# Attention turned by VectorE and memory instead of TensorE, in a deeper pipeline

### What is the reference?

```python
h = rms_norm(x, norm1_g); z = h @ w_in            # 256 x 6656
rq, rk, rv, rg, mq, mk, mv, gr, gm = split(z)
# retention, 4 heads, q and k of 128, v of 256; decay is lower triangular
ret = ((rq @ rk.T) * decay) @ rv                  # per head
ret = group_rms(ret) * silu(rg);  y_ret = ret @ w_ret_o
# attention, 8 heads of 64
p = softmax(mq @ mk.T * 64**-0.5 - slope * distance)   # causal
y_moba = (p @ mv) @ w_moba_o
x = x + (sigmoid(gr + b_r) * y_ret + sigmoid(gm + b_m) * y_moba) @ w_out
x = x + square(relu(rms_norm(x, norm2_g) @ w_up)) @ w_down
out = rms_norm(x, normf_g)
```

### Which lines change?

The transposes against the identity and the identity itself go. The probabilities are scaled on ScalarE, turned in 32x32 blocks on VectorE, stored scattered to a buffer in memory and loaded back; the normed retention output likewise. The decayed retention scores and the retention values are split into a high part and a remainder, and their product becomes three products in the split format. All attention work of TensorE stands in one place behind each even unit from 12 to 26, with the steps of a pair spread over five such places. Turns of the gates are issued at other weight loads, the flag for returned rows is split by parity, and half of the first unit's load is issued as two quarters.

```diff
@@ SyncE
+            def probs_to_memory(p):
+                sp.wait_ge(probs_blocked, 2 * p + 2)
+                if p:
+                    sp.wait_ge(probs_back, 16 * p)
+                for a in range(4):
+                    blocks = prob_blocks[32 * a:32 * a + 32, :].rearrange("p (g b j) -> p g b j", b=4, j=32)
+                    sp.dma_start(probs_to[a], blocks).then_inc(probs_out, 16)
+            def probs_turned_back(p):
+                sp.wait_ge(probs_out, 64 * p + 64)
+                if p:
+                    sp.wait_ge(moba_made, p)
+                sp.dma_start(probs_t.rearrange("p h c -> p (h c)"), probs_turned).then_inc(probs_back, 16)
+            def ret_to_memory(j):
...
+            def ret_turned_back(j):
...
             for u in range(SLOTS + 1, U_OUT):
...
+                if u in (20, 22, 24, 26):
+                    ret_to_memory((u - 20) // 2)
+                if u in (22, 24, 26, 28):
+                    probs_to_memory((u - 22) // 2)
+                if u in (25, 27, 29, 31):
+                    blocks_to_memory(O_NAT + (u - 25) // 2)
+                if u in (21, 23, 25, 27):
+                    ret_turned_back((u - 21) // 2)
+                if u in (23, 25, 27, 29):
+                    probs_turned_back((u - 23) // 2)
+                if u in (27, 29, 31):
+                    turned_back(O_NAT + (u - 27) // 2)
                 load(*unit(u))
@@ ScalarE
-            def probs_out(p):
-                act.wait_ge(pt_made, p + 1)
-                if p:
-                    act.wait_ge(moba_made, p)
-                nc.scalar.copy(probs_t[:, :, :], heads[:, :, 0:3 * P]).then_inc(pt_read, 1)
+            def probs_norm(p):
+                act.wait_ge(inverses_made, p + 1)
+                for h in range(2):
+                    for t, (a, b) in enumerate(((0, P), (P, 3 * P))):
+                        n = 2 * t + h
+                        nc.scalar.activation(scratch[:, h, a:b], scratch[:, h, a:b], ACT.Copy,
+                                             scale=prob_inv[:, n:n + 1]).then_inc(probs_normed, 1)
+            def scores_to_hi(j):
...
+                nc.scalar.copy(scores_hi, ret_scores).then_inc(rs_hi, 1)
+            def attention_of(n):
+                if 1 <= n < 5:
+                    ret_squares(n - 1)
+                if n >= 4:
+                    moba_hi(n - 4)
+                if 2 <= n < 6:
+                    softmax(n - 2)
+                if n < 4:
+                    scores_to_hi(n)
+                if 2 <= n < 6:
+                    probs_norm(n - 2)
@@ VectorE
+            def probs_turn(p):
+                if p:
+                    dve.wait_ge(probs_out, 64 * p)
+                for h in range(2):
+                    dve.wait_ge(probs_normed, 4 * p + 2 * h + 2)
+                    nc.vector.transpose(prob_blocks[:, 3 * P * h:3 * P * h + 3 * P], scratch[:, h, :]
+                                        ).then_inc(probs_blocked, 1)
+            def ret_turn(j):
...
+                for t in range(2):
+                    nc.vector.transpose(ret_blocks.rearrange("p (f t q) -> p t f q", f=2, t=2)[:, t, :, :],
+                                        nat_a[:, t, j * RET_V:(j + 1) * RET_V].rearrange("p (f q) -> p f q", f=2)
+                                        ).then_inc(ret_blocked, 1)
@@ TensorE
-            def moba_transposes(p):
...
-            def ret_turn(j):
...
             def moba_values(p):
-                pe.wait_ge(pt_read, p + 1)
-                for t, (a, b) in enumerate(((0, T), (T, T + P))):
+                pe.wait_ge(probs_back, 16 * p + 16)
...
+                for n, (t, a) in enumerate(((0, 0), (0, P), (1, 2 * P))):
                     for h in range(2):
...
-                        ins = nc.tensor.matmul(p_work[d, t * P:T], v, probs_t[:, h, a:b], start=(t == 0), stop=(t == 1))
+                        ins = nc.tensor.matmul(heads[d, min(n, 1), 3 * P:4 * P], v, probs_t[:, h, a:a + P],
+                                               start=(t == 0), stop=(n != 1))
             def ret_values(j):
-                pe.wait_ge(rs_read, 2 * j + 2)
...
-                nc.tensor.matmul(p_retv[:, 0:RET_V], ret_scores[:, 0:P], v[:, 0, :], start=True, stop=True)
-                nc.tensor.matmul(p_retv[:, RET_V:], ret_scores[:, P:T], v[:, 0, :], start=True, stop=False)
-                nc.tensor.matmul(p_retv[:, RET_V:], ret_scores[:, T:T + P], v[:, 1, :], start=False, stop=True
...
+                pe.wait_ge(rs_lo, j + 1)
...
+                for blocks in (((0, 0),), ((P, 0), (T, 1))):
...
+                        nc.tensor.matmul(into, scores_hi[:, a:a + P], v_of[:, 0, :], start=(n == 0), stop=False)
+                        nc.tensor.matmul(into, scores_hi[:, a:a + P], v_of[:, 1, :], start=False, stop=False)
+                        ins = nc.tensor.matmul(into, scores_lo[:, a:a + P], v_of[:, 0, :],
...
+            def attention_behind(u):
+                n = (u - FIRST_INSERTION) // 2
+                if n >= 4:
+                    if n == 4:
+                        pe.wait_ge(out_read, reads(O_GATE - 1))
+                    moba_values(n - 4)
+                if 2 <= n < 6:
+                    moba_scores(n - 2)
+                if 1 <= n < 5:
+                    ret_values(n - 1)
+                if n < 4:
+                    ret_scores_of(n)
```

More of the change, by code:

```diff
@@ L37 @@
 WARM_UP = 10
+FIRST_INSERTION = 12
 FIRST_UNITS = 3
@@ L108, in start_pieces, with hybrid_block @@
     return np.concatenate([xt, tiles], axis=2).transpose(1, 0, 2)
-def hybrid_block(nc, x, start, col_rows, weights, normf_g, consts, turned, hid_turned, out):
+def hybrid_block(nc, x, start, col_rows, weights, normf_g, consts, turned, hid_turned, probs_turned, ret_turned, out):
     x_v = x[0].rearrange("(t p) d -> p t d", p=P)
@@ L166, in hybrid_block @@
         ret_junk = squares_junk[:, :]
+        scores_hi = act_c[:, 3, :, :].rearrange("p a b -> p (a b)")[:, 0:3 * P]
+        ret_scores = nat_b[:, 0, 0:3 * P]
+        ret_v = act_b[:, :, :, :].rearrange("p (j t) h c -> p t h j c", t=2)
+        ret_blocks = nat_b[:, 0, 512:1024]
+        ret_back_at = nat_b[:, 1, 0:512]
+        prob_blocks = staged[:, PIECE:PIECE + 6 * P]
         row_blocks = staged[:, 3 * PIECE:4 * PIECE]
@@ L218, in hybrid_block @@
         probs_normed = sem("probs_normed")
-        pt_made = sem("pt_made")
-        pt_read = sem("pt_read")
+        probs_blocked = sem("probs_blocked")
+        probs_out = sem("probs_out")
+        probs_back = sem("probs_back")
+        ret_blocked = sem("ret_blocked")
+        ret_out = sem("ret_out")
+        ret_back = sem("ret_back")
+        inverses_made = sem("inverses_made")
         moba_made = sem("moba_made")
@@ L225, in hybrid_block @@
         rs_read = sem("rs_read")
+        rs_hi = sem("rs_hi")
+        rs_lo = sem("rs_lo")
+        v_hi = sem("v_hi")
         rv_made = sem("rv_made")
@@ L327, in _ @@
                     piece(sp, q, piece_loaded[q])
-                sp.dma_start(w_raw[:, u:u + 1, UNIT // 2:], weights[:, u:u + 1, UNIT // 2:]).then_inc(w_loaded[u], 16)
+                if u == 0:
+                    for q, landed in ((2, third_tile), (3, w_loaded[0])):
+                        sp.dma_start(w_raw[:, 0:1, quarter(0, q)], weights[:, 0:1, quarter(0, q)]).then_inc(landed, 16)
+                else:
+                    sp.dma_start(w_raw[:, 1:2, UNIT // 2:], weights[:, 1:2, UNIT // 2:]).then_inc(w_loaded[1], 16)
             load(2, 0)
@@ new lines, in ret_to_memory @@
+            def ret_to_memory(j):
+                sp.wait_ge(ret_blocked, 2 * j + 2)
+                if j:
+                    sp.wait_ge(ret_back, 16 * j)
+                for a in range(4):
+                    blocks = ret_blocks[32 * a:32 * a + 32, :].rearrange("p (g b j) -> p g b j", b=4, j=32)
+                    sp.dma_start(ret_to[a], blocks).then_inc(ret_out, 16)
+            def ret_turned_back(j):
+                sp.wait_ge(ret_out, 64 * j + 64)
+                if j:
+                    sp.wait_ge(rt_lo, j)
+                sp.dma_start(ret_back_at, ret_turned).then_inc(ret_back, 16)
@@ L526, in _ @@
                     rows(u // 2 - 1)
[L527 to L536, removed]
             def softmax(p):
@@ L570, in moba_hi @@
                 act.wait_ge(moba_made, p + 1)
-                nc.scalar.copy(act_c[:, p, 0, :], p_work[:, 0:T]).then_inc(mt_hi, 1)
+                if p + 2 < HEAD_PAIRS:
+                    act.wait_ge(logits_read, 2 * p + 6)
+                nc.scalar.copy(act_c[:, p, 0, :].rearrange("p (t q) -> p t q", t=2), heads[:, :, 3 * P:4 * P]
+                               ).then_inc(mt_hi, 1)
             def sigmoids(m):
                 act.wait_ge(cols_loaded, 16)
-                act.wait_ge(rows_back, 16 * m + 16)
+                act.wait_ge(rows_back[m % 2], 16 * (m // 2) + 16)
                 for g in range(4 * (m - O_NAT), 4 * (m - O_NAT) + 4):
@@ L578, in sigmoids @@
```

(147 more changed lines are left out.)

101 lines of the change are left out of this document (52 added, 49 removed).

### What does the profiler show before the change?

The page is one execution under the profiler, slowest core; times in us unless marked ns, Lnnn a source line. Parts: engine busy times, 40 slices in busy tenths (PEclk is TensorE's granted clock), DMA queues, the critical chain, the costliest instruction groups (busy, mean ns, idle before and its releaser), DMA issues.

```text
span 404.9 us, 4823 instructions
## 1 busy us (share of the span) xinstructions
PE 397.7 (98%) x1898; PEld 330.8 (82%) x1898; DVE 263.2 (65%) x290; ACT 211.3 (52%) x266; POOL 4.9 (1%) x12
## 2 busy tenths in 40 slices
PE   8999999999999999999999999999999999999993
PEld 7888888887877878888988888888888888888883
DVE  4766728655975875566959797765555575746534
ACT  5785464434545564694447642644444343545513
POOL 0000000000000000000000000000000000000001
PEclk9999999999999999999999999999999999999998
DMA  8999989985335675899425488999799986873102
GB/s 312 420 417 282 290 275 306 366 319 189 124 116 197 155 209 193 253 288 339 176 80 186 155 302 232 318 279 317 140 357 327 349 243 243 208 289 75 52 2 104
DMA packets 89877, 95.98 MB, mean 237 GB/s; under 512 B 76545, under 2 KB 76801, under 8 KB 81409
## 3 DMA queue, kind: packets, MB, share of 16 engines
q1 hardware_dynamic: 89712, 95.69, 72.7%
q10 hardware_dynamic: 144, 0.02, 0.0%
HBM read 85.21 MB, written 10.49 MB: 236 GB/s over the span
## 4 chain that ended last, share of the span: by engine, by line
PE 97%; issue 1%; DVE 0%; ACT 0%; POOLq 0%; POOL 0%; DVEq 0%
PE pair L1138 31%; PE pair L1368 22%; PE heads L1313 11%; PE pair L1102 8%; PE retv L1313 5%; PE work L1313 5%; PE pair L1105 4%; PE pair L1163 3%; PE pair L1167 1%; PE heads L1150 1%; PE heads L1188 1%; PE work L1207 1%; PE heads L1196 1%; PE pair L1287 1%; PE work L1214 0%
## 5 line engine op out<-in xcount | busy, mean ns | idle before, releaser
L726 DVE TENSOR_TENSOR w_lo<-w_raw,w_hi 128x2048 fp32r<-128x2048 f32 x65 | 148.0, 2283 | 65.3 <-ACT w_hi L452 65.3
L452 ACT CAST w_hi<-w_raw 128x2048 fp32r<-128x2048 f32 x65 | 123.9, 1910 | 84.3 <-PE retv L1313 28.1
L1138 PE MATMUL pair<-w_hi,act_a 128*128 128x512 f32 x368 | 117.6, 394 | 0.0
L1138 PEld LDWEIGHTS pair<-w_hi,act_a 128*128 128x128 f32 x368 | 69.1, 188 | 15.4 <-issue 1.2
L1368 PE MATMUL pair<-w_hi,act_b 128*128 128x512 f32 x256 | 79.7, 389 | 0.0
L1138 PE MATMUL pair<-w_lo,act_a 128*128 128x512 f32 x184 | 71.7, 390 | 0.0
L1368 PEld LDWEIGHTS pair<-w_hi,act_b 128*128 128x128 f32 x256 | 48.1, 188 | 9.9
L1368 PE MATMUL pair<-w_lo,act_b 128*128 128x512 f32 x128 | 49.8, 389 | 0.0
L1313 PE MATMUL heads<-w_hi,act_c 128*128 128x512 f32 x128 | 41.8, 389 | 0.0
L1138 PEld LDWEIGHTS pair<-w_lo,act_a 128*128 128x128 f32 x184 | 34.6, 188 | 7.0
L1368 PEld LDWEIGHTS pair<-w_lo,act_b 128*128 128x128 f32 x128 | 24.0, 188 | 5.0
(11 more groups left out here) (125 smaller groups left out, 428.7 us busy)
## 6 DMA issues: line engine op xcount, KB each, us to landing
w_raw<-weights_dram SPq DMA_DIRECT2D x66, 1024.0 KB, 5.8
hid_turned_dram<-staged SPq DMA_DIRECT2D x64, 128.0 KB, 3.3
staged<-hid_turned_dram SPq DMA_DIRECT2D x12, 512.0 KB, 5.5
staged<-start_dram SPq DMA_DIRECT2D x4, 512.0 KB, 5.7
qk<-hid_turned_dram SPq DMA_DIRECT2D x4, 512.0 KB, 8.0
w_raw<-weights_dram SPq DMA_DIRECT2D x2, 512.0 KB, 7.5
nat_b<-x_dram SPq DMA_DIRECT2D x1, 1024.0 KB, 14.8
nat_b<-start_dram SPq DMA_DIRECT2D x1, 1024.0 KB, 8.2
```

The costliest lines, as they stand in the source:

```text
L452: nc.scalar.copy(w_hi[:, slot, :], w_raw[:, slot, :]).then_inc(hi_made, 1)
L726: nc.vector.tensor_tensor(w_lo[:, slot, :], w_raw[:, slot, :], w_hi[:, slot, :].bitcast(F32), ALU.subtract).then_inc(lo_made, 1)
L1138: ins = nc.tensor.matmul(pair[parity][:, t, :], moving[:, 4 * half + k, part, t * P:(t + 1) * P], w[:, k, :], start=(half == 0 and k == 0 ...
```

### What were the times without the change?

| | |
|---|---|
| time, median of 3 | 407.09 us (406.96 to 407.1) |
| profiled execution: time, span | 406.7 us, 404.9 us |
| TensorE busy, granted clock | 397.7 us (98%), 0.997 |
| VectorE, ScalarE busy | 263.2 us (65%), 211.3 us (52%) |
| chain that ended last | TensorE 97% |

### Did it help?

Change in run time: +0.9%.

The changed kernel took 410.7 us (median of 4 runs, 409.04 to 411.26) against 407.02 us before: ratio 1.009, 95% interval 1.0066 to 1.0115. It is slower by 0.9%, and its runs spread over 2.2 us. The profiled execution is the fastest of the four: 409.04 us, span 407.3 us.

A forecast was written before the change was run, and what follows sets the result against it. The prediction took TensorE, busy 397.7 of 404.9 us, to bound the stage. Taking off 4.8 us for four heads and perhaps 0.4 us for operand changes, with nothing for waits, it forecast 402.0 us, from 400.0 to 405.5.

The forecast's parts named there:

- What TensorE is relieved of: On TensorE: 1.2 us less for one head, 4.8 us for four, plus perhaps 0.4 us around the insertions.
- 5.2 us of transposes: On TensorE, per head or pair: six probability transposes go, 0.71 us, and four retention transposes, 0.44 us.
- retention products: Retention values on TensorE: six passes of about 1.3 us become nine split products of 1.1 to 1.2, 0.1 to 0.2 less.
- changes of operand: On TensorE around the insertions, four per two units becoming one: perhaps another 0.4 us saved.
- What the transfers do: Weight-load queue: added stores and reads bring its engines near full, but short delays are absorbed; no time added.
- 87 GB/s more: Weight-load queue: 1.3 MB more per two units of about 15 us, on top of 207 GB/s from 125 to 180 us.
- strongest way to lose: Saturated queue or in-order waits holding weight loads: TensorE stands some 2 us in each of four turns, 410 us; slower 0.10.

### Why was the prediction wrong?

The forecast was 402.0 us, from 400.0 to 405.5; the kernel took 410.7 us.

**What TensorE is relieved of: right.** The forecast took 5.2 us of transposes, retention products and changes of operand off TensorE. With every store of this stretch written in long pieces (the arrangement of the blocks left out), in the changed kernel's own order, TensorE stood nowhere in the stretch and the span was 398.6 us instead of 404.9, 6.3 us less. Of these, 0.7 us come before the attention (the product that follows the first units starts at 21.79 us instead of 22.45), a part that the sum does not have. From there to the first product of the attention output, at 184.23 us instead of 190.51, it is 5.6 us. By the medians of that comparison, 401.29 against 406.49 us, the change is then worth 5.2 us.

**What the transfers do: the step that failed.** The prediction saw the transfer engines come near full and went on that "the pipeline gives each turn two units of time and a weight load about as much, so I expect short delays to be absorbed"; its sum gave the waits nothing. They were not absorbed: TensorE waited 1.06, 3.30 and 1.69 us, and the clock that fell behind the longest of these cost some 1.7 us more. The forecast counted bytes, 87 GB/s more; what counted was the time of small pieces and who waits behind them. The added stores are in runs of 32 values, 128 bytes; the page of the profile counts 97,664 packets under 512 B after and 76,545 before. In the changed kernel the engines' share is 0.97 from 125 to 180 us at only 251 GB/s. The store of a branch gate's rows (0.5 MB, also in 128-byte pieces), which took 2.76 us to issue in the kernel before, holds SyncE 5.6 us. The read back of the probabilities stands behind it on SyncE's queue, and TensorE needs that read within two units.

**What holds the store.** The gate's store at 161.64 us follows a weight load of 1 MB issued at 160.91. Its third issue takes 3.60 us and ends at 166.57, and the load lands at 166.6 us; in each of the four gates' stores the third issue ends within 0.2 us of the landing of the load ahead. In long pieces the first of these stores was issued in 1.78 us and done 3.3 us before the load ahead of it landed. So what holds the issuing engine is a store in small pieces behind a load that has not landed; no run shows why it waits for the landing.

**The main cause, shown.** TensorE waits for transfers in small pieces on a stretch that they fill: 1.06 and 3.30 us for the turned probabilities of the last two pairs of heads, 1.69 us behind a late weight load, and some 1.7 us because the granted clock was 0.50 from 173 to 175 us, behind the longest wait (two groups of eight products took 176.68 - 172.22 = 4.46 us, undisturbed 2.8). That is 7.8 us. The span is 8.7 us longer than with long pieces (407.3 against 398.6), and of the other 0.9 us 0.4 are there before the attention's first scores, 0.3 are a wait for VectorE at 198.65 us, and 0.2 were not traced. Less the 6.3 us saved, this makes the 2.4 us by which the span grew. The three other runs, of which none was profiled, were another 1.5 to 2.2 us longer. Long pieces in all these stores, with order, bytes and waits unchanged, gave 401.29 us: 9.4 us less than the change, and 0.9884 times the kernel before (0.9867 to 0.9902). Long pieces in the attention's stores alone gave 407.16 us, in the gates' alone 405.02 us; both are needed.

The Trainium skill, page "DMA: Bandwidth & Descriptors", section "Specifications", puts the smallest transfer for line rate at 512 B and says that smaller ones need a read-modify-write. The trace agrees that with 128-byte pieces in the mix less is moved: 251 GB/s against 329 GB/s at shares of 0.97 and 0.93; no run here shows the mechanism.

**Not the bytes.** The kernel with long pieces moves the same 101.15 MB as the changed one and has none of its waits. The same stores and reads back added to the old kernel, where nobody waits for them, left it at 406.78 us against 406.64 (ratio 1.0001, 0.9991 to 1.0011), though a gate's store then held SyncE 9.49 us; the engines' share was 0.85 there from 125 to 180 us, not 0.97. Weight loads are issued units ahead and bore that; a result that TensorE needs soon does not.

**Not the order of issues, or only in part.** All turns two weight loads later gave 408.67 us: the late weight load was cured, the waits for the probabilities stayed at 1.73 and 4.08 us. The gates' stores put behind the reads back gave 410.45 us with later turns and 412.27 us without: most of the wait moved to the gates and the weights. In these runs the gates' stores still stood behind a weight load; a place with no load outstanding ahead of them was not tried. An idle stretch of the transfer engines from 85 to 95 us, while SyncE waits for the first retention blocks, looks like lost capacity in the trace; with long pieces it stands there just so and the kernel takes 401.29 us, 400.77 us with the turns later.

**Another issuing engine does not help.** With the turns two loads later and the gates' stores issued by ScalarE, three of these took 8.18, 10.34 and 9.60 us to issue, the fourth 5.72 us, and the kernel 419.81 us. TensorE then waited no more for the read back of the probabilities, but 8.7 us for work that stood behind ScalarE. So the run does not clear SyncE's queue of its part; it shows that the hold moves with the stores. The Trainium skill, "DMA: Bandwidth & Descriptors", section "Issuing engines are not separate DMA queues", says that transfers of all issuing engines run on the same 16 transfer engines. The rows agree: one of ScalarE's issues ended at 152.2 us, as a weight load issued by SyncE landed, at 152.4. The section adds that the time to initiate is usually small beside the transfer; here it was 8 to 10 us of an engine that had other work, where a weight load took 5.9 us to land, and the measurement decides.

**The other side.** The prediction's strongest way to lose named full transfers and in-order waits that hold TensorE some 2 us in each of four turns, at 410 us, and gave slower a chance of 0.10. The mechanism is what happened, but not evenly: the first two pairs passed without a wait, and the loss fell on the last two pairs, on one late weight load, and on the clock, of which only the clock was not named. That its 8 us come close to the 8.7 us measured is in part luck. What stays open is how much long pieces owe to each of their two effects, issues that are not held and freer engines: no run separates them.

### What carries over to other kernels?

Before a turn through memory replaces work on the bounding engine, price its stores by their pieces and by the time that they hold the issuing engine behind a load that has not landed, not by bytes; then look at what stands behind them and how soon the bounding engine needs it. A store that held the queue for 9 us was free where only early loads stood behind it, and holds of 5.6 us came with waits of 1.06 and 3.30 us where a result did. Moving the issues about gained 2 us of 9.4 at best, and moving them to another engine lost 11 us against the same kernel without the move; long pieces, which leave the arrangement of the blocks out, gained all 9.4.

### What did the runs show of the hardware?

- Four issues of a 0.5 MB store in 128-byte pieces held the issuing engine from 2.78 to 9.49 us in one and the same run, at shares of the transfer engines of 0.94 and 0.75. The long hold ended as the read back issued just ahead of the store landed (160.4 and 160.5 us); ahead of the short one stood only small stores. In long pieces four such issues took 1.78 us and were done 3.3 us before the load ahead of them landed.
- That is so for issues by ScalarE too: up to 10.34 us, during which ScalarE ran nothing, and one issue ended (152.2 us) as a load that SyncE had issued landed (152.4 us).
- A stand of TensorE of 3.30 us, to 171.41 us, was followed by a granted clock of 0.50 from 173 to 175 us and 0.69 from 175 to 177 us, which cost another 1.7 us: this wait cost more than its length.
